# A hybrid decoder layer with 32 experts: register loads without range assertions, and weight units loaded in halves

### What does this kernel compute?

```python
D_MODEL, N_EXPERTS, TOP_K, D_EXPERT = 1024, 32, 4, 1024

def expert_block(args):
    xe, e = args
    hid = xe @ w1[e] + b1[e]                  # w1[e]: 1024 x 2048, 8 MB
    gate = jnp.minimum(hid[:, :D_EXPERT], SWIGLU_LIMIT)
    up = jnp.clip(hid[:, D_EXPERT:], -SWIGLU_LIMIT, SWIGLU_LIMIT)
    act = gate * jax.nn.sigmoid(SWIGLU_ALPHA * gate) * (up + 1.0)
    return act @ w2[e] + b2[e]                # w2[e]: 1024 x 1024, 4 MB
```

### Which lines change?

The 64 token registers are loaded without the run-time check that each lies between 0 and 319. Each weight unit after the first expert's is loaded by two transfers of 1 MB, each into its half of the slot, and each as soon as TensorE has counted that half as used. TensorE therefore counts `used` twice per unit (all counts start at one), the order of the products inside units 1 and 2 is changed so that the first half is done after half of the unit, and the waits on `used` and `landed` are counted anew. TensorE still waits for a whole unit before it begins it.

```diff
@@ SyncE, loop over experts
                 for u in range(6):
                     s = uslot[u]
-                    sp.wait_ge(used[s], through)
                     src = w1[bass.ds(expert * 4 + u, 1)] if u < 4 else w2[bass.ds(expert * 2 + u - 4, 1)]
-                    sp.dma_start(unit_dst(u), src.rearrange("a p k n -> p (a k) n")).then_inc(landed[s], 16)
+                    src = src.rearrange("a p k n -> p (a k) n")
+                    per = 1 if u < 4 else 2
+                    for half in range(2):
+                        sp.wait_ge(used[s], through * 2 + half)
+                        rows = slice(per * half, per * half + per)
+                        sp.dma_start(unit_dst(u)[:, rows, :], src[:, rows, :]).then_inc(landed[s], 16)
@@ GpSimd, loop over blocks
                     _, tokens = nc.values_load_multi_w_load_instructions(token_list[0:1, s0:s0 + 32], engines=[pool.engine],
-                                                                         min_val=0, max_val=TOK - 1)
+                                                                         min_val=0, max_val=TOK - 1,
+                                                                         skip_runtime_bounds_check_because=
+                                                                         "each is the number of at most one token, or zero")
@@ TensorE, hidden(): the products with w1
-                    pe.wait_ge(landed[s], e * 16 + 16 * (before[s] + 1))
-                    for part, bank in enumerate((GATE_B, UP_B)):
...
+                    pe.wait_ge(landed[s], e * 32 + 16 * (before[s] + 1))
+                    gate_first = [(0, 0), (1, 0), (0, 1), (1, 1)]
+                    row_first = [(0, 0), (0, 1), (1, 0), (1, 1)]
+                    for kk, part in row_first if u in (1, 2) else gate_first:
+                        bank = (GATE_B, UP_B)[part]
...
-                        for kk in range(2):
-                            k = 2 * u + kk
-                            for g in range(2):
-                                c0 = 1024 * part + 512 * g
-                                m = mm(ps[64 * g:64 * g + 64, bank, :], xselT[:, k, :], w[:, kk, c0:c0 + 512], k == 0, False)
+                        k = 2 * u + kk
+                        for g in range(2):
+                            c0 = 1024 * part + 512 * g
+                            m = mm(ps[64 * g:64 * g + 64, bank, :], xselT[:, k, :], w[:, kk, c0:c0 + 512], k == 0, False)
...
-                    m.then_inc(used[s], 1)
+                        if part == 1:
+                            m.then_inc(used[s], 1)
@@ TensorE, rest(): the products with w2
-                    m.then_inc(used[s], 1)
+                        if kk % 2:
+                            m.then_inc(used[s], 1)
@@ TensorE, ahead of the first block
+            for s in range(6):
+                pe.sem_inc(used[s])
             hidden(0, 0, first=True)
```

More of the change, by code:

```diff
@@ L508, in _ @@
             nb = sp.value_load(tab[0:1, 96 + NE - 1:96 + NE], min_val=1, max_val=MAXB)
-            sp.wait_ge(used[uslot[0]], nb)
+            sp.wait_ge(used[uslot[0]], nb * 2 + 1)
             sp.dma_start(slots[uslot[0]].rearrange("p k n -> p (k n)")[:, 0:2048].rearrange("p (k n) -> p k n", k=2),
@@ L513, in _ @@
             for c in range(2):
-                sp.wait_ge(used[uslot[1 + c]], nb)
+                sp.wait_ge(used[uslot[1 + c]], nb * 2 + 1)
                 sp.dma_start(slots[uslot[1 + c]], wg[:, :, c * 512:(c + 1) * 512]).then_inc(landed[uslot[1 + c]], 16)
@@ L1088, in hidden @@
                     w = slots[s].rearrange("p k n -> p (k n)").rearrange("p (k n) -> p k n", k=2)
-                    pe.wait_ge(landed[s], e * 16 + 16 * (before[s] + 1))
-                    for part, bank in enumerate((GATE_B, UP_B)):
-                        if first and u == 0 and part == 1:
+                    pe.wait_ge(landed[s], e * 32 + 16 * (before[s] + 1))
[3 more added lines that the diff above has]
+                        bank = (GATE_B, UP_B)[part]
+                        if first and u == 0 and (kk, part) == (0, 1):
                             pe.wait_ge(sem("order_ready"), 5)
-                        if first and u == 1 and part == 0:
+                        if first and u == 1 and (kk, part) == (0, 0):
                             tables()
-                        if first and u == 3 and part == 0:
+                        if first and u == 3 and (kk, part) == (0, 0):
                             list_tokens(1)
@@ L1098, in hidden @@
                             pe.wait_ge(sem("bias_chain"), 5)
-                        if u == 0 and part == 1:
+                        if u == 0 and (kk, part) == (0, 1):
                             pe.wait_ge(sem("ysb_ready"), b * 4 + 2)
-                        for kk in range(2):
-                            k = 2 * u + kk
-                            for g in range(2):
-                                c0 = 1024 * part + 512 * g
-                                m = mm(ps[64 * g:64 * g + 64, bank, :], xselT[:, k, :], w[:, kk, c0:c0 + 512], k == 0, False)
-                        if u == 3 and part == 0:
+                        k = 2 * u + kk
+                        for g in range(2):
+                            c0 = 1024 * part + 512 * g
+                            m = mm(ps[64 * g:64 * g + 64, bank, :], xselT[:, k, :], w[:, kk, c0:c0 + 512], k == 0, False)
+                        if u == 3 and (kk, part) == (1, 0):
                             pe.wait_ge(sem("ebc_ready"), b + 1)
                             hidden_bias(0, GATE_B)
-                    m.then_inc(used[s], 1)
+                        if part == 1:
+                            m.then_inc(used[s], 1)
                 hidden_bias(1, UP_B)
@@ L1193, in _ @@
             pe.wait_ge(sem("gate_col_ready"), nb * 2)
-            pe.wait_ge(landed[uslot[0]], 16 * (before[uslot[0]] + NE + 1))
+            pe.wait_ge(landed[uslot[0]], 16 * (before[uslot[0]] + 2 * NE))
             ple_product(0)
@@ L1203, in _ @@
             for half in range(1, 3):
-                pe.wait_ge(landed[uslot[half]], 16 * (before[uslot[half]] + NE + 1))
+                pe.wait_ge(landed[uslot[half]], 16 * (before[uslot[half]] + 2 * NE))
             pe.wait_ge(sem("hT_odd_ready"), KD + 2)
@@ L1439, in _ @@
                 ACTF(actT.rearrange("p j c -> p (j c)"), ps[:, GATE_B, :], ACT.Copy).then_inc(sem("actT_ready"), 1)
-                act.wait_ge(used[uslot[5]], b + 1)
+                act.wait_ge(used[uslot[5]], b * 2 + 3)
                 act.wait_ge(sem("gate_col_ready"), b * 2 + 3)
```

### Where does the old version spend its time?

One profiled execution on the slowest core, in us unless ns is written; L12 is line 12 of the kernel. 1 busy time (PEld: TensorE's weight loads), 2 busy tenths in 40 slices (PEclk: granted clock), 3 DMA queues, 4 the chain that ended last, 5 costly groups with the idle time before them and its releaser, 6 DMA issues.

```text
span 1614.0 us, 29603 instructions
## 1 busy us (share of the span) xinstructions
PE 1506.6 (93%) x8022; PEld 702.8 (44%) x8023; DVE 512.5 (32%) x1106; ACT 299.6 (19%) x492; POOL 389.4 (24%) x2384
## 2 busy tenths in 40 slices
PE   7999999999999978999898999989999989999898
PEld 5677776676576522323233332323233323333233
DVE  4665323134652432222222222222222222222233
ACT  3224222122410201111111111111111111111123
POOL 1321202012103013333333332323333333323220
PEclk9999999999999998999999999999999999999999
DMA  5234221216584667999969999969999978999961
GB/s 181 105 116 132 93 72 59 98 57 210 180 260 150 280 279 314 429 429 428 429 282 430 428 429 428 428 277 430 428 428 429 428 333 373 428 429 428 428 240 33
DMA packets 72036, 477.65 MB, mean 296 GB/s; under 512 B 7531, under 2 KB 18340, under 8 KB 47332
## 3 DMA queue, kind: packets, MB, share of 16 engines
q1 hardware_dynamic: 68982, 466.99, 70.9%
q0 software_dynamic: 2480, 8.98, 2.0%
q10 hardware_dynamic: 528, 1.05, 0.2%
HBM read 470.12 MB, written 6.62 MB: 295 GB/s over the span
## 4 chain that ended last, share of the span: by engine, by line
PE 34%; POOLq 29%; issue 18%; POOL 14%; DVE 3%; DMA 1%; ACT 1%; DVEq 0%; ACTq 0%
PE ps L660 33%; POOLq L647 28%; POOL arena L650 14%; POOLq L650 1%; DMA arena<-in_w_in 1%; DVE arena L1649 1%; DMA arena<-in_state_delta 1%; DVE arena L1804 0%; DVE arena L1646 0%; PE ps L739 0%; DVE arena L1711 0%; DMA arena<-in_x_prompt 0%; PE ps L853 0%; DVE arena L1650 0%; PE ps L793 0%
## 5 line engine op out<-in xcount | busy, mean ns | idle before, releaser
L660 PE MATMUL ps<-arena 128*64 128x512 f32 (+11 forms) x7678 | 1460.8, 466 | 90.5 <-DVE arena L1945 79.8
L660 PEld LDWEIGHTS ps<-arena 128*64 128x64 f32 (+7 forms) x7678 | 659.9, 145 | 880.9 <-issue 698.0
L650 POOL COPY arena<-arena 128x8 f32 x2240 | 297.4, 197 | 723.2 <-issue 723.2
L1939 DVE COPY arena<-arena 128x512 f32<-128x512 f32 x35 | 14.9, 427 | 341.0 <-POOL arena L650 341.0
L1931 DVE TENSOR_SCALAR arena<-ps 128x512 f32<-128x512 f32 x35 | 24.2, 692 | 309.7 <-PE ps L660 309.7
L1442 ACT ACTIVATE arena<-ps,arena 128x512 bf16<-128x512 f32 x35 | 24.1, 688 | 363.0 <-DVE arena L1947 363.0
L1437 ACT ACTIVATE arena<-arena 128x512 f32<-128x512 f32 x35 | 22.1, 632 | 348.1 <-DVE arena L1931 348.1
L1437 ACT ACT_TABLE_LOAD x35 | 44.9, 1283 | 10.3 <-DVEq L1909 9.7
L1439 ACT ACTIVATE arena<-ps 128x512 f32<-128x512 f32 x35 | 20.9, 598 | 104.3 <-PE ps L1119 104.3
L1533 DVE SCALAR_TENSOR_TENSOR arena<-arena 128x344 f32<-128x344 f32 x48 | 35.5, 740 | 1.7
L1950 DVE SCALAR_TENSOR_TENSOR arena<-ps,arena 128x512 f32<-128x512 f32 x35 | 26.3, 752 | 26.5 <-ACT arena L1442 26.5
(11 more groups left out here) (287 smaller groups left out, 646.8 us busy)
## 6 DMA issues: line engine op xcount, KB each, us to landing
arena<-in_moe_w SPq DMA_DIRECT2D x192, 2048.0 KB, 15.1
arena<-in_w_in SPq DMA_DIRECT2D x15, 2048.0 KB, 10.8
arena<-in_state_delta POOLq DMA_DIRECT2D x16, 512.0 KB, 6.4
arena<-in_w_proj_a SPq DMA_DIRECT2D x2, 2048.0 KB, 11.3
out_sd_s<-arena SPq DMA_DIRECT2D x8, 512.0 KB, 5.7
arena<-in_w_proj_b SPq DMA_DIRECT2D x2, 2048.0 KB, 11.3
arena<-in_w_out SPq DMA_DIRECT2D x2, 2048.0 KB, 7.9
arena<-in_ple_gate_w SPq DMA_DIRECT2D x2, 2048.0 KB, 23.6
```

Of the source, the lines that this page charges most:

```text
L650: m = pool.tensor_copy(xg[:, :, s0 + i:s0 + i + 1], h2T[:, :, bass.ds(token, 1)])
L660: return pe.matmul(out, lhsT, rhs, start=first, stop=last, skip_group_check=True)
```

### How fast was the old version?

| what | value |
|---|---|
| time before, median of three runs | 1621.0 us (1616.48 to 1621.02) |
| the profiled execution's own time | 1615.82 us |
| its span | 1614.0 us |
| TensorE matmul busy | 1506.6 us (93%) |
| VectorE busy | 512.5 us (32%) |
| GpSimd busy | 389.4 us (24%) |
| ScalarE busy | 299.6 us (19%) |
| moved by DMA, mean rate | 477.65 MB, 296 GB/s |
| mean granted TensorE clock | 0.977 |

### What happened to the run time?

Run time went down by 0.76%.

The changed kernel takes 1607.08 us (median of 8 runs, 1602.53 to 1611.11) against 1619.9 us for the kernel before in the same comparison: ratio 0.9924, 95% interval 0.9908 to 0.9939. The profiled execution took 1604.75 us, its span is 1602.9 us (1614.0 before), and the mean granted TensorE clock 0.992 (0.977 before).

The account below looks back on a forecast made before the run. The prediction took the gather on GpSimd to set the pace, with the weights as the next limit once it leaves the path: 1621 - 19 (shorter dips, lead at the end) + 6 (packets) = 1608 us, range 1597 to 1619.

Parts of the forecast that it names:

- 4 us at the end: End of the kernel: the weight stream's lead there was to give 4 us, part of the 19 us gain.
- The gather sets the pace, and without the assertions it leaves the path: Loop over blocks, GpSimd: a block takes 27.7 us; without assertions the gather takes some 13 us and leaves the path.
- The weights will not allow the 84 us: Loop over blocks: 25.3 us per block would save 84 us, but an expert's 12.58 MB need 29.3 us at 429 GB/s.
- The three stops of the stream shrink by 15.5 us: Weight traffic at the experts with two blocks: three dips, 42 us in sum, shrink by about 4, 5.5 and 6 us.
- the last unit is used as it lands: At the dips: TensorE lives on arriving weights, uses the last unit on landing, and starts the next block without the 1.69 us wait.
- A half slot is free 0.9 us sooner: Weight slots at the dips: loading by halves frees a half slot 0.9 us sooner, part of the dips' shrinking.
- The packets cost 6 us: Weights' queue: halves double the packets; for 8 KB packets a fifth of the possible 33 us was charged, 6 us.
- upper bound of 22 ns: Weights' queue: its other packets, 1.4 KB on average, suggest up to 22 ns of fixed cost per packet.
- the 33 us that 22 ns would have cost: Weights' queue: whole cost on 23,808 more packets, 16 engines, makes the kernel about 1635 us; chance of slower 0.09.

### Why was the prediction right, and which terms were off?

The kernel got 12.8 us faster (1619.9 to 1607.08 us, ratio 0.9924). **The cause is the removal of the range assertions: alone, with the weight units loaded whole as before, it brings 1616.0 to 1597.8 us (ratio 0.9894). The halves, alone, bring nothing (1619.5 against 1616.0 us, ratio 1.0019), and on top of the removal they cost about 8 us (1606.3 against 1598.6 us side by side).** Without the assertions GpSimd gathers a block's columns in 13.2 us instead of 27.7 us. Of the 17.3 us that the profiled span lost with the removal alone, 10.8 us are a stop of the weight stream at the first gather that no longer happens and 6.4 us are shorter stops later; a later start of the stream and a shorter end of the kernel behind it, about 3.5 us each, cancel.

The forecast was 1608 us: 1621, less 15.5 us for shorter stops of the weight stream and 4 us at the end (together 19), plus 6 us for smaller packets. The mechanism was right, the weights as the next limit included. That the total came within 1 us is luck: the packets cost 9 us more than forecast and the stops gave 5 us less, and a term that was not in the sum, the first blocks, gave 10.8 us.

- *The gather sets the pace, and without the assertions it leaves the path.* Right. The gather's share of the chain that ended last went from 42% (28% register loads, 14% copies) to nothing, and TensorE no longer waits about 2.4 us per block for the gate column, which VectorE makes after it has copied the gathered columns.
- *The weights will not allow the 84 us that 35 blocks at TensorE's own pace would save.* Right, and this made the forecast small. With the gather gone a block takes 29.8 us where weights are waited for, which is 12.58 MB at 422 GB/s; behind an expert with two blocks a block runs at TensorE's own 24.9 us (839.28 to 864.19 us, from one block's transposes to the next's).
- *The three stops of the stream shrink by 15.5 us.* The stream stops at each expert with two blocks, since all slots are full until the second block uses them. Too much was expected: 42.4 us became 32.1 us, 10.3 us less. The step that failed is "the last unit is used as it lands". TensorE waits for each `w1` unit but not for the two `w2` units. At the first of these experts the last `w1` unit's products, the bias, the combination with the last block's rows, the transposes and the `w2` products take TensorE 14.9 us (5.82, 0.75 and 8.32 us, overlaps aside), while the stream needs 9.9 us for the two `w2` units. So the stream ends at 817 us and TensorE leaves the last unit at 823.4 us, 6 us later, and the stop is longer by that.
- *A half slot is free 0.9 us sooner.* Right. With the assertions out, the three stops sum to 36.0 us with whole units and 32.1 us with halves, 1.3 us each; but whole units ran at 429 GB/s and halves at 422. With whole units in runs of 8 KB, also at 422 GB/s, the sum is 34.7 us, and the difference 0.9 us each.
- *The packets cost 6 us.* Too little, by a factor of 2.5. The stream fell from 429 to 422 GB/s; for 390 MB (31 experts) that is 924.3 - 909.3 = 15 us. Spread over 23,808 packets more on 16 engines it is 10.1 ns each: half of the upper bound of 22 ns that the queue's smaller packets had suggested, where the forecast charged a fifth of it. That it is the packets and not the number of transfers was seen with units loaded whole but in runs of 8 KB: as many transfers as before, 422 GB/s, 1608.95 us against 1597.8 us. At 10.1 ns the 33 us that 22 ns would have cost, and with them a slower kernel, did not come.
- *Not in the sum at all: the first blocks.* TensorE waited 14.80 us for the first gather, and the stream stopped for 10.8 us behind it. Both are gone. The forecast was built on the pace of the steady blocks and left out the start, where the gather has nothing to overlap with.

By the profiled executions, along the stream: it starts 0.9 us earlier, the stop at the start is worth 10.8 us, the three later stops 10.3 us, and the lower rate costs 15 us; sum 7 us. The remaining 4 of the 11.1 us between the two spans are the lead at the end, which the forecast put at 4 us: the weight stream's full rate ends near 1542 us in the kernel before and near 1534.5 us in the changed kernel, about 72 and 68 us ahead of the end of the span.

The Trainium skill, page "DMA: Bandwidth & Descriptors", section "Measured", gives about 10.5 ns per packet where it explains the floor of a 4 KB transfer, which was issued from GpSimd. The 10.1 ns worked out here is of that size, but it is for one more 8 KB packet on its engine and in SyncE's queue, and no run here shows that the two are the same cost. The Trainium skill, in the same section, has the rule to batch transfers to at least 1 MiB for at least 75% of the peak. The trace agrees, since halves of 1 MB keep 422 of the 429 GB/s; the 1.6% between them mattered here because the stream was the limit.

With the assertions out and whole units the kernel took 1597.8 us, some 3 us more than the 1595 us forecast for it. In its profile the granted clock was 0.50 (1.2 GHz) from 562 to 574 us, ahead of the stream's start, against 0.91 in the changed kernel, and the stream started at 580.7 us instead of 576.4 us. The other two profiles without assertions and with whole units show the same (0.59 and 0.50, streams from 583.6 and 580.7 us); the kernel before and the other profiles with halves do not (0.86 to 1.00, streams from 577.3 to 578.3 us). Why the clock was lower in that stretch stays open; no experiment was made on it.

### What carries over to other kernels?

When the pace-setter of a loop is removed, forecast from the next limit, and count what makes that limit's stream stop, the start of the loop included, since there nothing overlaps a producer. Halving a transfer to free its buffer sooner is worth the stop it shortens (here about 1 us, three times) and makes every packet of the stream smaller (here 15 us in all); where the stream is the limit, keep the long contiguous run per partition, or halve a tile in a way that keeps it. Two edits that came together are to be measured apart: here one of them paid for the other.

### What did the runs show of the hardware?

One load stream from HBM kept 429 GB/s with 16 KB in a run and 422 GB/s with 8 KB, the same in every profile of either kind, and doubling the number of transfers on top of the smaller runs changed nothing that the windows show (422 in both). In the kernel before, TensorE stood still from 596.4 to 611.2 us, and the granted clock was at 0.50, that is 1.2 GHz, from 600 to 616 us; with the assertions out TensorE did not stop there and the clock stayed at 1.00. On GpSimd, taking out the range assertions cut the time between the two halves of a gather's copies from 9.00 us to 1.67 us for 32 registers.
